# A mixture-of-experts routing stage: shorter VectorE chain to the row indices, slot weights computed behind block 0's rows

**Profiler page.** How to read it: one execution, slowest core, us unless ns; L and a number is a source line. 1 busy time by engine, 2 the same in 40 slices (tenths; PEclk the granted TensorE clock), 3 DMA queues, 4 the chain that set the end, 5 groups by cost and what they waited for, 6 DMA issues and landing times.

```text
span 1280.7 us, 16480 instructions
## 1 busy us (share of the span) xinstructions
PE 1205.5 (94%) x5517; PEld 949.1 (74%) x5517; DVE 750.0 (59%) x1076; ACT 658.3 (51%) x988; POOL 318.9 (25%) x274
## 2 busy tenths in 40 slices
PE   5998999989999999999999999999957999999995
PEld 3875666657877787777888787777846888888883
DVE  4345665642322555462546555345366999999994
ACT  4235666673122343444435445632245887888882
POOL 0026555410000343451113443100001322222221
PEclk8998999999999999999999999999977999999997
DMA  5321111112222322222323521124365999999991
GB/s 181 110 87 50 37 47 50 50 50 75 95 94 98 108 74 82 78 89 99 100 97 118 179 82 66 50 66 165 110 262 192 371 394 397 396 397 395 394 379 38
DMA packets 59529, 198.51 MB, mean 155 GB/s; under 512 B 10646, under 2 KB 11414, under 8 KB 59344
## 3 DMA queue, kind: packets, MB, share of 16 engines
q1 hardware_dynamic: 51648, 183.15, 39.8%
q0 software_dynamic: 7680, 14.41, 3.2%
q10 hardware_dynamic: 144, 0.20, 0.0%
HBM read 198.52 MB, written 12.58 MB: 165 GB/s over the span
## 4 chain that ended last, share of the span: by engine, by line
PE 78%; DMA 5%; DVE 5%; ACT 4%; issue 4%; POOL 2%; DVEq 0%; POOLq 0%; ACTq 0%
PE ps L553 39%; PE ps L758 14%; PE ps L546 11%; DMA work<-out_x,out_i 3%; DMA out_x<-work,out_i 2%; ACT work L811 2%; PE ps L640 2%; PE ps L660 1%; PE ps L684 1%; PE ps L671 1%; PE ps L561 1%; DVE h_split L1460 1%; PE ps L708 1%; PE ps L643 1%; PE ps L623 1%
## 5 line engine op out<-in xcount | busy, mean ns | idle before, releaser
L553 PE MATMUL ps<-h_split,w_split 128*128 128x512 f32 x1752 | 445.4, 405 | 3.0 <-DVE big L1171 2.9
L553 PEld LDWEIGHTS ps<-h_split,w_split 128*128 128x128 f32 x1752 | 325.8, 189 | 92.8 <-issue 27.2
L1118 DVE TENSOR_TENSOR w_split<-big,w_split 128x1024 fp32r<-128x1024 f32 x137 | 190.1, 1389 | 196.7 <-ACT w_split L811 195.7
L758 PE MATMUL ps<-h_split,o_split 128*128 128x512 f32 x1152 | 276.3, 398 | 6.3 <-DVE h_split L1460 3.3
L811 ACT ACTIVATE h_split<-big 128x1024 fp32r<-128x1024 f32 (+1 forms) x200 | 208.2, 1044 | 96.7 <-PE ps L758 52.1
L758 PEld LDWEIGHTS ps<-h_split,o_split 128*128 128x128 f32 x1152 | 217.0, 191 | 53.3 <-DVE h_split L1460 5.5
L1460 DVE TENSOR_TENSOR h_split<-big,h_split 128x1024 fp32r<-128x1024 f32 x192 | 224.6, 1221 | 7.4 <-ACT h_split L811 4.7
L811 ACT ACTIVATE w_split<-big 128x1024 fp32r<-128x1024 f32 x137 | 144.1, 1053 | 129.9 <-PE ps L546 68.2
L553 PE MATMUL ps<-o_split,w_split 128*128 128x512 f32 (+1 forms) x768 | 156.8, 363 | 1.1 <-DVE work L1185 0.9
L553 PEld LDWEIGHTS ps<-o_split,w_split 128*128 128x128 f32 x768 | 131.0, 188 | 23.8 <-issue 1.8
L546 PE MATMUL ps<-w_split,h_split 128*128 128x512 f32 x528 | 123.7, 395 | 8.7 <-DVE h_split L1138 7.0
(11 more groups left out here) (192 smaller groups left out, 1156.5 us busy)
## 6 DMA issues: line engine op xcount, KB each, us to landing
big<-in_experts SPq DMA_DIRECT2D x192, 512.0 KB, 6.0
big<-in_w SPq DMA_DIRECT2D x137, 512.0 KB, 3.3
big<-in_xT SPq DMA_DIRECT2D x4, 512.0 KB, 6.1
big<-in_x SPq DMA_DIRECT2D x1, 2048.0 KB, 7.5
out_x<-big SPq DMA_DIRECT2D x4, 512.0 KB, 4.0
h<-big SPq DMA_DIRECT2D x4, 512.0 KB, 7.0
work<-in_decay POOLq DMA_DIRECT2D x4, 256.0 KB, 3.0
big<-in_memT SPq DMA_DIRECT2D x1, 1024.0 KB, 5.6
```

Of the source, the lines that this page charges most:

```text
L553: last = mm(out, w[:, k * P:(k + 1) * P], x[:, a, k, :], start=(k == 0 and n == 0), stop=(k == KT - 1 and n == 2))
L758: last = mm(ps[:, first_bank + half, :], x[:, a, kk, :], w[:, half * 512:(half + 1) * 512], start=(kk == 0 and n == 0), stop=(kk == depth ...
L1118: nc.vector.tensor_tensor(w_split[:, 1, c % SPLIT, :], raw[:, c % RAW, :], f(w_split[:, 0, c % SPLIT, :]), ALU.subtract).then_inc(lo_ready, 1)
```

**Timings so far.**

| | before |
|---|---|
| median of 3 executions | 1283.21 us (1282.12 to 1283.55) |
| the profiled execution | 1282.53 us, span 1280.7 us |
| PE busy | 1205.5 us (94%) |
| DVE busy | 750.0 us (59%) |
| ACT busy | 658.3 us (51%) |
| mean granted TensorE clock | 0.976 of full speed |

**Reference program.**

```python
def grouped_moe(h, router_w, router_bias, w_gate, w_up, w_down):
    t = h.reshape(-1, h.shape[-1])
    scores = jax.nn.sigmoid(t @ router_w)
    biased = scores + router_bias
    group_score = lax.top_k(biased.reshape(-1, N_GROUPS, EXPERTS_PER_GROUP), TOP_K)[0].sum(-1)
    top_group = jnp.argmax(group_score, axis=-1)
    masked = jnp.where(top_group[:, None] == expert_group[None, :], biased, -jnp.inf)
    _, idx = lax.top_k(masked, TOP_K)                     # two experts of one group
    sel = jnp.take_along_axis(scores, idx, axis=-1)
    w = sel / jnp.sum(sel, axis=-1, keepdims=True)
    gates = jnp.einsum('tk,tke->te', w, jax.nn.one_hot(idx, N_EXPERTS))
    out = jnp.zeros_like(t)
    for e in range(N_EXPERTS):
        a = jax.nn.silu(t @ w_gate[e]) * (t @ w_up[e])
        out = out + gates[:, e:e + 1] * (a @ w_down[e])
    return out.reshape(h.shape)
```

**Patch.** Six things are changed. ScalarE's table with the logarithm is loaded by hand after the high part of the last merged tile, and the later logarithm of the row norms loads none. The number of blocks of each expert comes from one comparison with a table of thresholds (`over`, one more small transfer) and one reduction, in place of six steps, and the first slot of a token needs one step fewer. The eight one-hot lane matrices are written by two instructions of 128x512 in place of eight of 128x128. The expert of each block is computed behind the row indices, no longer ahead of them. Each token's two chosen experts are marked by two comparisons (`hot2`) ahead of the row indices; the slot weights are worked out from them behind the low part of block 0's rows and ahead of the low part of the fifth weight chunk, in seven steps in place of eleven. The slot weights' matmuls take both parts side by side, so that there are eight of 48 columns in place of sixteen of 24; in TensorE's program they stand where they stood, between block 0's turned rows and its first weight chunk, and VectorE adds the two halves later.

```diff
--- before.py
+++ after.py
@@ -255,7 +255,7 @@
         w_flat = w_split[:].rearrange("p a r n -> p (a r n)")
         lane_hot = w_flat[:, 0:2 * TT * P].rearrange("p (j s) -> p j s", s=P)
         block_ids = w_flat[:, 1024:1024 + 2 * TT * IDX_COLS].rearrange("p (j b) -> p j b", b=IDX_COLS)
-        block_w = w_flat[:, 2048:2048 + 4 * TT * IDX_COLS].rearrange("p (a j b) -> p a j b", a=2, b=IDX_COLS)
+        block_w = w_flat[:, 2048:2048 + 4 * TT * IDX_COLS].rearrange("p (j a b) -> p j a b", a=2, b=IDX_COLS)
         before_r, ones_r = o_flat[:, 3072:3072 + P], o_flat[:, 3072 + P:3072 + 2 * P]
 
         sel_wide = o_flat[:, 3072 + 2 * P:3072 + 2 * P + (2 * TT + 1) * N_EXPERTS]
@@ -273,13 +273,14 @@
         iota = carve(IDX_COLS)
         bias_b = carve(TT * N_EXPERTS)
         before, ones = carve(P), carve(P)
-        lanes, block_at = carve(P), carve(IDX_COLS)
+        lanes, block_at, over = carve(P), carve(IDX_COLS), carve(TT)
         token_f = carve(2 * TT)
         sums = carve(6 * TT).rearrange("p (a t) -> p a t", a=6)
         r64 = [carve(TT * N_EXPERTS) for _ in range(10)]
         r256a, r256b = carve(256), carve(256)
         r384 = carve(IDX_COLS * N_EXPERTS)
         r16 = [carve(16) for _ in range(12)]
+        hot2 = carve(2 * TT * N_EXPERTS).rearrange("p (a n) -> p a n", a=2)
         token_w = carve(2 * TT).rearrange("p (a t) -> p a t", a=2)
         in_block = carve(2 * TT * IDX_COLS).rearrange("p (j b) -> p j b", b=IDX_COLS)
         w_rows = carve(2 * TT * IDX_COLS).rearrange("p (j b) -> p j b", b=IDX_COLS)
@@ -339,6 +340,7 @@
         acc_cleared, acc_in, out_copied, last_stored = (
             sem("acc_cleared"), sem("acc_in"), sem("out_copied"), sem("last_stored"))
         pool_steps = sem("pool_steps")
+        lane_ready, hot2_ready = sem("lane_ready"), sem("hot2_ready")
         lane_w_ready, lane_w_done = sem("lane_w_ready"), sem("lane_w_done")
         cum_zero, id_ready = sem("cum_zero"), sem("id_ready")
         act_chain, dve_chain, pool_chain = sem("act_chain"), sem("dve_chain"), sem("pool_chain")
@@ -442,7 +444,7 @@
             sp.wait_ge(o_lo, 3 * KT)
             for dst, name in ((router, "router"), (order4, "order4"), (iota, "iota"), (bias_b, "bias_b"),
                               (before, "before"), (ones, "ones"), (lanes, "lanes"), (block_at, "block_at"),
-                              (token_f, "tokens"), (gain_b, "gain_b")):
+                              (token_f, "tokens"), (over, "over"), (gain_b, "gain_b")):
                 sp.dma_start(dst, dram[name]).then_inc(tab_in, 16)
 
             sp.wait_ge(lo_ready, len(CHUNKS))
@@ -578,7 +580,7 @@
 
                 n = g * TT + tt
                 pe.wait_ge(xg_copied, n + 1)
-                pe.wait_ge(tab_in, 16 * 10)
+                pe.wait_ge(tab_in, 16 * 11)
                 for k in range(4):
                     last = mm(ps[:, 3, n * N_EXPERTS:(n + 1) * N_EXPERTS], xgT[:, k, tt * P:(tt + 1) * P],
                               router[:, 4 * g + k, :], start=(k == 0), stop=(k == 3))
@@ -742,9 +744,8 @@
             turn_rows()
             pe.wait_ge(lane_w_ready, 1)
             for j in range(2 * TT):
-                for a in range(2):
-                    last = mm(ps[:, 7, 0:IDX_COLS], lane_hot[:, j, :], block_w[:, a, j, :], start=(j == 0 and a == 0),
-                              stop=(j == 2 * TT - 1 and a == 1))
+                last = mm(ps[:, 7, 0:2 * IDX_COLS], lane_hot[:, j, :], block_w[:, j].rearrange("p a b -> p (a b)"),
+                          start=(j == 0), stop=(j == 2 * TT - 1))
             last.then_inc(lane_w_done, 1)
             turns = pe.value_load(blocks_i[0:1, IDX_COLS:IDX_COLS + 1], min_val=TOP_K * S // P - 1, max_val=MAX_BLOCKS - 1)
             n_blocks = turns + 1
@@ -920,6 +921,9 @@
                 elif kind == "o_mem":
                     act.wait_ge(merge_done, KT + i + 1)
                     run(h_split[:, 0, i, :], merged[:, i, :], ACT.Copy).then_inc(m_hi, 1)
+                    if i == KT - 1:
+                        nc.scalar.preload_act_table_set("natural_log_exp_and_others")
+                        table[0] = "natural_log_exp_and_others"
 
             def row_square(g, tt):
 
@@ -1152,7 +1156,7 @@
                         nc.vector.tensor_copy(mv[:, 1, g * 512:(g + 1) * 512], ps[:, SCORE + 2 * g + 1, :]).then_inc(nat_read, 1)
                     elif kind == "out":
                         dve.wait_ge(xn_in, 16)
-                        dve.wait_ge(tab_in, 16 * 10)
+                        dve.wait_ge(tab_in, 16 * 11)
                         dve.wait_ge(m_hi, KT)
                         for tt in range(TT):
                             cols = slice(g * 512, (g + 1) * 512)
@@ -1384,26 +1388,30 @@
             link(V.reciprocal(denom, denom))
 
             dve.wait_ge(pos_done, 1)
-            count, blocks, ends, starts = r16[6], r16[7], r16[8], r16[9]
-            link(V.tensor_copy(count, ps[:, 5, TT * N_EXPERTS:(TT + 1) * N_EXPERTS]))
-            link(V.tensor_scalar(blocks, count, 0.5, None, ALU.is_gt))
-            for n in range(1, TT):
-                link(V.scalar_tensor_tensor(blocks, count, n * P + 0.5, blocks, ALU.is_gt, ALU.add))
-            link(V.tensor_scalar(blocks[:, 0:1], blocks[:, 0:1], 1.0, None, ALU.max))
+            blocks, ends, starts = r16[7], r16[8], r16[9]
+            over4 = r256a[:, 0:TT * N_EXPERTS].rearrange("p (e n) -> p e n", n=TT)
+            link(V.tensor_tensor(over4, ps[:, 5, TT * N_EXPERTS:(TT + 1) * N_EXPERTS].unsqueeze(2).to_broadcast([P, N_EXPERTS, TT]),
+                                 over.unsqueeze(1).to_broadcast([P, N_EXPERTS, TT]), ALU.is_gt))
+            link(V.tensor_reduce(blocks, over4, AX.X, ALU.add))
             link(V.tensor_tensor_scan(ends, ones[:, 0:N_EXPERTS], blocks, 0.0, ALU.mult, ALU.add))
             link(V.tensor_tensor(starts, ends, blocks, ALU.subtract))
             link(V.scalar_tensor_tensor(by_token(pos), starts.unsqueeze(1).to_broadcast([P, TT, N_EXPERTS]), float(P),
                                         by_token(ps[:, 5, 0:TT * N_EXPERTS]), ALU.mult, ALU.add))
 
             far = float(IDX_COLS * P)
-            link(V.tensor_scalar(t64a, sel, -far, far, ALU.mult, ALU.add))
-            link(V.tensor_tensor(t64a, t64a, pos, ALU.add))
+            link(V.scalar_tensor_tensor(t64a, pos, -far, sel, ALU.add, ALU.mult))
             slots = r16[10][:, 0:2 * TT]
             first, second = slots[:, 0:TT], slots[:, TT:]
-            link(V.tensor_reduce(first, by_token(t64a), AX.X, ALU.min))
+            low, high = r16[6][:, 0:TT], r16[6][:, TT:2 * TT]
+            link(V.tensor_reduce(low, by_token(t64a), AX.X, ALU.min))
             link(V.scalar_tensor_tensor(t64b, pos, 1.0, sel, ALU.add, ALU.mult))
-            link(V.tensor_reduce(second, by_token(t64b), AX.X, ALU.max))
-            link(V.tensor_scalar(second, second, -1.0, None, ALU.add))
+            link(V.tensor_reduce(high, by_token(t64b), AX.X, ALU.max))
+            V.tensor_tensor(by_token(hot2[:, 0]), by_token(t64a), low.unsqueeze(2).to_broadcast([P, TT, N_EXPERTS]),
+                            ALU.is_equal).then_inc(hot2_ready, 1)
+            V.tensor_tensor(by_token(hot2[:, 1]), by_token(t64b), high.unsqueeze(2).to_broadcast([P, TT, N_EXPERTS]),
+                            ALU.is_equal).then_inc(hot2_ready, 1)
+            V.tensor_scalar(first, low, far, None, ALU.add)
+            link(V.tensor_scalar(second, high, -1.0, None, ALU.add))
 
             by_block = (lambda ap: ap[:, 0:2 * TT * IDX_COLS].rearrange("p (j b) -> p j b", b=IDX_COLS))
             lane_in, start_in = by_block(r256a), by_block(r256b)
@@ -1413,37 +1421,28 @@
             link(V.scalar_tensor_tensor(in_block, lane_in, float(P), start_in, ALU.is_lt, ALU.mult))
             link(V.tensor_tensor(lane_in, lane_in, in_block, ALU.mult))
             lane = r16[11][:, 0:2 * TT]
-            link(V.tensor_reduce(lane, lane_in, AX.X, ALU.add))
+            V.tensor_reduce(lane, lane_in, AX.X, ALU.add).then_inc(lane_ready, 1)
+            dve.wait_ge(lane_ready, 1)
             link(V.tensor_tensor(block_ids, in_block, token_f.unsqueeze(2).to_broadcast([P, 2 * TT, IDX_COLS]), ALU.mult))
-            for j in range(2 * TT):
-                V.tensor_scalar(lane_hot[:, j, :], lanes, lane[:, j:j + 1], None, ALU.is_equal).then_inc(hot_ready, 1)
+            for j in range(0, 2 * TT, 4):
+                V.tensor_tensor(lane_hot[:, j:j + 4, :], lanes.unsqueeze(1).to_broadcast([P, 4, P]),
+                                lane[:, j:j + 4].unsqueeze(2).to_broadcast([P, 4, P]), ALU.is_equal).then_inc(hot_ready, 4)
 
             be = r384.rearrange("p (b e) -> p b e", e=N_EXPERTS)
             link(V.tensor_tensor(be, iota.unsqueeze(2).to_broadcast([P, IDX_COLS, N_EXPERTS]),
                                  ends.unsqueeze(1).to_broadcast([P, IDX_COLS, N_EXPERTS]), ALU.is_ge))
+            dve.wait_ge(rows_done, 1)
```

(28 more changed lines are left out.)

**After the run.** Run time stayed within half a per cent, up by 0.19%.

The changed kernel took 1285.72 us (median of 20 executions, 1283.12 to 1287.79), the kernel before 1283.12 us in 20 executions beside it: a ratio of 1.0019, 95% interval 1.0012 to 1.0026. It is slower by 0.19%, some 2.4 us (the medians differ by 2.6 us). The profiled execution took 1283.87 us, span 1282.0 us; TensorE's mean granted clock was 0.975.

A forecast was written before the change was run, and what follows sets the result against it. The prediction took the start of the expert matmuls, behind ScalarE's and VectorE's waits, to bound the kernel. Its terms, -3.5 + 2.05 + 1.8 = +0.35 us, gave 1283.2 us, range 1281.0 to 1285.2.

The forecast's parts named there:

- What bounds the stage: Output projection to expert matmuls: TensorE only waits, about 937 to 970.46 us; the change is worth what it moves that start.
- The exposed weights: Ahead of block 0's first chunk: seven VectorE steps, about 2.05 us, and eight matmuls, 1.8 us, now exposed.
- What is taken away ahead of them: Ahead of the slot weights: shorter work lets the rows' low part end near 966.9 us in place of 970.4, 3.5 us earlier.
- the table load: On the chain ahead of the last logits: its 1.28 us is taken away.
- the short steps: VectorE steps of about 0.2 us, six ahead of the slots removed against some four added: about 0.6 us net gain.
- the wide lane matrices: Lane matrices ahead of the row index: 1.66 us become about 1.1 us, though TensorE's index matmuls start later in them.
- the eleven weight steps: Ahead of block 0's weight parts: all steps, which ended at 963.99, go; the parts begin near 961.0 in place of 964.57.
- The clock: Start of the blocks: named only for a slower end, the low clock coming back some 3 us later behind the new gap.
- the sentence on how it might end slower: Whole kernel: about 1286.5 us if the table load delays weight splits by 1.28 us and the clock returns some 3 us later.
- The table load by hand: At the output projection: the sum counts its removal from the chain, 1.28 us, and no cost at its new place.
- The way to a slower end by way of held-up weight splits: Output projection: the hand-made table load might hold up the weight splits by its 1.28 us.
- The sum: Start of block 0's expert matmuls: -3.5 + 2.05 + 1.8 = +0.35 us, so it hardly moves and the rest follows.

**Why the forecast of no change missed.**

Stretches in this part are counted from the start of the last group of eight transposes of the output projection, at 936.45 us in the trace before and 935.24 us in the trace after.

The main cause is outright this: the first expert matmul of block 0 now waits for the slot weights, which are computed behind block 0's rows, and for their eight matmuls, which TensorE's program has ahead of the first weight chunk. VectorE's seven steps took 2.05 us and the matmuls 1.72 us until the first expert matmul, all exposed: 3.77 us, against 2.3 us that the rest of the change took away ahead of them. With only those eight matmuls moved behind the fifth weight chunk the kernel took 1281.5 us in place of 1285.7, and with the seven steps put back ahead of block 0's weight parts 1282.0 us, against 1283.1 of the kernel before. Doing this one part alone on the kernel before made it 1288.9 us.

**What bounds the stage: right, the clock aside.** The forecast had the time follow the start of block 0's matmuls, with nothing but waits ahead of it on TensorE. The change of the stretch from the end of the output projection to block 1's rows, read from one trace each, and the change of the median time against before go together to within 1 us: +2.25 and +2.6 us (the change), -0.9 and -1.1 (weight steps put back), -0.6 and -1.6 (matmuls behind the fifth chunk), +0.6 and +0.1 (gap filled), +2.9 and +3.0 (table load put back), +6.1 and +5.8 (weight steps moved alone). The changed kernel with eight lane matrices by eight instructions is left out of this: it ran once, with +2.55 us in the stretch and a time 4.6 us above the median of before.

**The exposed weights: right.** Forecast 2.05 us of steps and 1.8 us of matmuls; measured 2.05 and 1.72. The basis was the 0.22 us of each matmul at 1.2 GHz, whether of 24 or of 48 columns.

**What is taken away ahead of them: over-sized, the first failed step.** The forecast had the low part of block 0's rows end 3.5 us sooner. It ended 33.95 us into the stretch before and 31.67 us after, 2.3 us sooner. The terms up to the row index came out near their sizes: 1.06 us from the table load (1.28 forecast), 0.56 us from the short steps (0.6 forecast), and 0.63 us from the wide lane matrices and the later expert-of-block steps (0.56 forecast for the matrices, and nothing for the steps). That is 2.25 us where 2.4 was forecast.

The remaining 1.1 us of the 3.5 could only come from the eleven weight steps that no longer stand ahead of the weight parts, and it did not come: from the row index to the end of the rows' low part it was 9.73 us before and 9.70 us after. The forecast let VectorE's weight parts (4.63 us) and the rows' low part (1.28 us) alone decide that end. It gave nothing to the other path, from the row index through the gather, the turning of the rows and ScalarE's high part, and with the weight steps out of the way that path ends last. VectorE idled 0.30 us for ScalarE's part, and the rows were turned 4.20 us after the gather began in place of 3.48 us. On the kernel before, with its weight steps moved alone and the rows turned 3.45 us after the gather, the low part came 0.76 us sooner; the 0.75 us that the gather takes longer here uses up nearly all of that. Why the gather took longer was not shown.

The wide lane matrices were no clear gain. Two instructions of about 0.65 us hold back four matrices each; TensorE begins at 0.75 us behind the first in place of 0.34, its eight matmuls of 1.9 us end last, and VectorE idled 0.97 us ahead of the row index. What made the row index sooner there is that the last four expert-of-block steps, 1.2 us, no longer stand ahead of it. Behind it they hold up the flag that lets the weight parts begin, which came only 1.0 us sooner. VectorE's weight parts began 2.7 us earlier in the stretch (28.12 us to 25.45 us), not 3.5. That they began at 960.69 us, close to the 961.0 of the forecast, is luck: the whole trace of after runs 1.2 us ahead there. In all the first expert matmul came 1.43 us later, where +0.35 us was forecast.

**The clock: the second failed step.** The forecast had block 0 take what it took, and named a late clock only in the sentence on how it might end slower. It took 13.65 us in place of 12.83. Before, TensorE worked without a pause from 965.23 us, with the turned rows and the sixteen small matmuls leading straight into block 0, and the clock rose from 1.2 to 2.4 GHz at 974.0 us, 3.5 us into block 0. After, it idled 4.5 us between the turned rows and the slot weights, and the clock rose at 976.0 us, 5.3 us into block 0. With that gap filled by 18 transposes of no use the clock rose 2.8 us into block 0, block 0 took 12.48 us, and the kernel 1283.2 us in place of 1285.7. So what filling the gap gives back is shown, 2.5 us by the medians. That the gap put off the clock against before is less sure. The Trainium skill, in "TensorE: Matmul & The Clock Gate", "What's actually happening", says that activity releases a throttle and that the point of the change varies between runs, as the hardware's watching is not aligned with the kernel's work. A spread is seen here too, though between kernels with one trace each: over seven kernels without a filled gap the rise came between 3.5 and 5.8 us behind the first expert matmul, and not in the order of their pauses. With the seven steps put back ahead of the weight parts the pause was 1.4 us and the rise came after 5.1 us. With the weight steps moved alone on the kernel before, the pause was 5.4 us, ahead of the small matmuls, and the rise came after 4.7 us.

**The table load by hand: harmless, as the sum had it.** The way to a slower end by way of held-up weight splits did not happen. The stretch of 72 and then 24 output-projection matmuls and on to the last transposes took 48.95 us before (887.50 to 936.45) and 48.92 us after (886.32 to 935.24). With the load put back at the logarithm the sigmoid and the first expert matmul came 1.0 to 1.1 us later, but the time, 1285.5 us against 1282.5 of before beside it, could not be told from the changed kernel's. The Trainium skill, in "ScalarE: Activation LUTs", "What ACT_TABLE_LOAD costs", gives about 1283 ns for a load; the trace has 1.28 us.

**The sum.** +1.43 us of start and +0.82 us of clock are 2.25 us, where +0.35 and 0 were forecast; the medians differ by 2.6 us. From the turning of block 1's rows to the end the two traces differ by 0.3 us (297.6 and 297.8 us). The rest lies within what the interval leaves open (1.5 to 3.3 us). How the loss splits between start and clock is known to about 1 us only: with the gap filled the first expert matmul still came 34.98 us into the stretch, 1.0 us later than before, and the time was within 0.1 us of before. The forecast range ended at 1285.2 us, half a microsecond short.

**What to carry to other kernels.**

Work moved behind a critical step is hidden only if every engine's program lets it be: look for the consumer, here eight matmuls that still stood ahead of the expensive ones, and move it too. When one engine's chain is shortened, work out afresh which chain ends last, with the other engines' steps and the transfers (here the gathered rows, where VectorE's weight steps had ended last), and count both traces from a common event, since they drift by a microsecond or two. And look at the clock behind an idle gap on TensorE ahead of dense work: with a gap of 4.5 us block 0 took 0.8 us more than before the change, and 1.2 us more than with the gap filled.

**What the runs showed of the hardware.**

The clock rose during small transposes of no use and fell again soon behind them, in one trace. Eighteen of 128 columns began at 964.27 us straight behind the turned rows, and the clock was at 2.4 GHz near 966.2 us. They ended at 967.32 us, a pause of 1.64 us followed, and the clock was at 1.2 GHz again from about 969.6 us, when the slot weights' matmuls already ran, to 973.0 us. Small work did not always bring it back so soon: in the kernel before, the turned rows and sixteen small matmuls ran without a pause from 965.23 to 970.41 us, all at 1.2 GHz.

Small matmuls at 1.2 GHz took 0.22 us each with 24 columns (3.57 us for 16) and with 48 (1.72 us for eight until the next began), so halving their number halved their time. At 2.4 GHz eight of 48 columns took 0.81 us until the next began, about half of the 1.72.
